# An eight-core decoder-layer kernel: the spread norm row is read from two PSUM banks, and the first transposes and the squares' output are placed elsewhere

## What was changed

GC and the tile norm_gb are gone; NM 1 to NM 7 read the spread norm row from PSUM banks 4 and 5. So that these banks stay untouched, the transposes of even tiles go to banks 6 and 7 (they went to 2 and 3) and those of odd tiles to banks 2 and 3 (they went to 4 and 5). The squares' output, which nothing reads, goes to an SBUF tile in place of banks 6 and 7; the first partition of that tile also receives the norm row at the start, so SQ 0 waits until the row has been copied out of it. The waits on GC's semaphore go, and the gates' matmuls, which use bank 6, wait on the low part of tile 6 in place of the last sum of squares.

```diff
@@ -123,7 +123,7 @@
 
 
 ORDER = """
-F F F NM0 F F F F GB Wl SQ0 F Wh F GC XT0 F F NM1 SQ1 F Wl F VN7:0 F Wh XT1 VN7:1 SQ2 NM2 NM3 SQ3 E VN3:0 XT2 E VN3:1 SQ4 NM4
+F F F NM0 F F F F GB Wl SQ0 F Wh F XT0 F F NM1 SQ1 F Wl F VN7:0 F Wh XT1 VN7:1 SQ2 NM2 NM3 SQ3 E VN3:0 XT2 E VN3:1 SQ4 NM4
     XT3 Wh E Wl VN4:0 NM5 SQ5 Wl Wh GW VN4:1 XT4 SQ6 E VN5:0 VN5:1 SQ7 NM6 NM7 XT5 Wl Wh Q0:0 Wl Wh VN6:0 E VN6:1 XT6 XT7 Wl Wh
     Wl Wh Q0:1 E Kslc.0:0 E Kslc.0:1 QE0 Kslc.1:0 E Wh QT0 Kslc.1:1 Wl VT:0 VT:1
 S0 E VTT N0 Ck.0:0 X0 Ck.1:0 VTE
...
@@ -315,6 +315,11 @@
 
         scores = ps[:, 2:4, :].rearrange("p b c -> p (b c)")
         turned = ps[:, 4:6, :].rearrange("p b c -> p (b c)")
+        spread = turned
+
+        def turn_bank(n):
+
+            return (6, 2)[n % 2]
 
 
         over_tokens, (xh, xl) = region([("over_h", [P, KT, T]), ("over_l", [P, KT, T])], [("xh", [P, KT, T], r32), ("xl", [P, KT, T], r32)])
...
@@ -333,12 +338,13 @@
                              ("out_row", [P, D])], kv_set(0))
         og_dil, x_own, final_gb, out_row = tail0[0:2], tail0[2], tail0[3], tail0[4]
         start, cmp_tmp, tail1, kv1 = region(
-            [(f"xt{i}", [P, D]) for i in range(3)] + [("norm_gb", [P, D]), ("xn0", [P, D]), ("xn1", [P, D])],
+            [(f"xt{i}", [P, D]) for i in range(3)] + [("squares", [P, D]), ("xn0", [P, D]), ("xn1", [P, D])],
             [("blocks", [P, 2, CMP_STRIDE // 2, NG * CP + 2]), ("w1", [P, 2, CMP_STRIDE // 2, 2 * DH]), ("gel", [DH, 3, NG * CP + 2]),
              ("hid", [DH, 2, NG * CP])],
             [("merged_h", [P, KT, P], r32), ("merged_l", [P, KT, P], r32), ("square", [P, D]), ("h_row", [P, D]), ("mix_dil", [P, 2, HALF])],
             kv_set(1))
-        xt, norm_gb, xn = start[0:3], start[3], start[4:6]
+        xt, squares, xn = start[0:3], start[3], start[4:6]
+        norm_row = squares[0:1, :]
         blocks, w1, gel, hid = cmp_tmp
         merged_h, merged_l, square, h_row, mix_dil = tail1
         wc_set, late = region(
...
@@ -580,16 +586,13 @@
                         pe.wait_ge(s_xn_half, 1)
                     else:
                         pe.wait_ge(s_xn, n + 1)
-                    if n == 1:
-
-                        pe.wait_ge(s_const, 1)
                     if n >= 2:
                         pe.wait_ge(s_xl, n - 1)
                     for k in range(KT):
                         if n == 0 and k == KT // 2:
                             last.then_inc(s_turn_half, 1)
                             pe.wait_ge(s_xn, 1)
-                        last = nc.tensor.transpose(ps[:, 2 + 2 * (n % 2) + k // 4, (k % 4) * P:(k % 4 + 1) * P],
+                        last = nc.tensor.transpose(ps[:, turn_bank(n) + k // 4, (k % 4) * P:(k % 4 + 1) * P],
                                                    xn[n % 2][:, k * P:(k + 1) * P], ident[:, :])
                     last.then_inc(s_turn, 1)
 
...
@@ -632,7 +635,7 @@
 
                                     if k == KT // 2:
                                         pe.wait_ge(s_gl, 1)
-                                        pe.wait_ge(s_sq, NT)
+                                        pe.wait_ge(s_xl, NT - 1)
                                     for m in (2 * k - KT, 2 * k - KT + 1):
 
                                         nc.tensor.matmul(ps[:, 6, 0:2 * NGATE], xh[:, m, OWN * P:T], wghl[:, m, :], start=(m == 0),
...
@@ -921,12 +924,15 @@
                 def square_sum(n):
 
                     act.wait_ge(s_x[n % 3], 16 * (n // 3 + 1))
-                    nc.scalar.activation(ps[:, 6:8, :].rearrange("p b c -> p (b c)"), xt[n % 3][:, :], ACT.Square,
+                    if n == 0:
+
+                        act.wait_ge(s_row, 2)
+                    nc.scalar.activation(squares[:, :], xt[n % 3][:, :], ACT.Square,
                                          accum_out=stat[:, 0, n:n + 1]).then_inc(s_sq, 1)
                     act.wait_ge(s_sq, n + 1)
                     nc.scalar.activation(stat[:, 1, n:n + 1], stat[:, 0, n:n + 1], ACT.Sqrt, scale=1.0 / D, bias=eps[:, :]).then_inc(s_rt, 1)
 
-                act.dma_start(norm_gb[0:1, :], norm_g.rearrange("(o d) -> o d", o=1)).then_inc(s_g, 16)
+                act.dma_start(norm_row, norm_g.rearrange("(o d) -> o d", o=1)).then_inc(s_g, 16)
 
                 for c in range(2):
                     act.dma_start(touched[:, 2 * c:2 * c + 2], w_chunks[c].rearrange("(a b) c -> a b c", b=8)[:, 0, 0:2]).then_inc(s_touch, 16)
...
@@ -938,18 +944,14 @@
                         cut_high(step[1])
                     elif step[0] == "SQ":
                         square_sum(step[1])
-                    elif step[0] == "GC":
-
-                        act.wait_ge(s_xn, 1)
-                        nc.scalar.activation(norm_gb[:, :], ps[:, 4:6, :].rearrange("p b c -> p (b c)"), ACT.Copy).then_inc(s_const, 1)
                     elif step[0] == "XT":
                         n = step[1]
-                        t, bank = TILE_ORDER[n], 2 + 2 * (n % 2)
+                        t, bank = TILE_ORDER[n], turn_bank(n)
                         if n == 0:
                             act.wait_ge(s_turn_half, 1)
-                            nc.scalar.activation(xh[:, 0:4, t * P:(t + 1) * P], ps[:, 2, :].rearrange("p (k t) -> p k t", t=P), ACT.Copy).then_inc(s_xh_half, 1)
+                            nc.scalar.activation(xh[:, 0:4, t * P:(t + 1) * P], ps[:, bank, :].rearrange("p (k t) -> p k t", t=P), ACT.Copy).then_inc(s_xh_half, 1)
                             act.wait_ge(s_turn, 1)
-                            nc.scalar.activation(xh[:, 4:8, t * P:(t + 1) * P], ps[:, 3, :].rearrange("p (k t) -> p k t", t=P), ACT.Copy).then_inc(s_xh, 1)
+                            nc.scalar.activation(xh[:, 4:8, t * P:(t + 1) * P], ps[:, bank + 1, :].rearrange("p (k t) -> p k t", t=P), ACT.Copy).then_inc(s_xh, 1)
                             continue
                         act.wait_ge(s_turn, n + 1)
                         nc.scalar.activation(xh[:, :, t * P:(t + 1) * P], ps[:, bank:bank + 2, :].rearrange("p b (k t) -> p (b k) t", t=P),
...
@@ -1155,11 +1157,9 @@
                             nc.vector.scalar_tensor_tensor(xn[0][:, cols], xt[0][:, cols], stat[:, 2, 0:1], ps[:, 4 + b, :],
                                                            ALU.mult, ALU.mult).then_inc(done, 1)
                         return
-                    if n == 1:
-                        dve.wait_ge(s_const, 1)
                     if n >= 2:
                         dve.wait_ge(s_turn, n - 1)
-                    nc.vector.scalar_tensor_tensor(xn[n % 2][:, :], xt[n % 3][:, :], stat[:, 2, n:n + 1], norm_gb[:, :],
+                    nc.vector.scalar_tensor_tensor(xn[n % 2][:, :], xt[n % 3][:, :], stat[:, 2, n:n + 1], spread,
                                                    ALU.mult, ALU.mult).then_inc(s_xn, 1)
 
                 nc.vector.memset(mix_nsa[:, 0, 0:P], 1.0).then_inc(s_ones, 1)
...
@@ -1168,9 +1168,9 @@
 
                 dve.wait_ge(s_g, 16)
                 dve.wait_ge(s_zero, 1)
-                nc.vector.tensor_copy(table[0:1, 0:HALF], norm_gb[0:1, 0:HALF]).then_inc(s_row, 1)
+                nc.vector.tensor_copy(table[0:1, 0:HALF], norm_row[:, 0:HALF]).then_inc(s_row, 1)
                 dve.wait_ge(s_zero_dve, 1)
-                nc.vector.tensor_copy(table[0:1, HALF:T], norm_gb[0:1, HALF:T]).then_inc(s_row, 1)
+                nc.vector.tensor_copy(table[0:1, HALF:T], norm_row[:, HALF:T]).then_inc(s_row, 1)
                 for step in SCHEDULE:
                     if step[0] == "Wl":
                         cut_low(step[1])
...
@@ -1178,11 +1178,11 @@
                         normed(step[1])
                     elif step[0] == "XT":
                         n = step[1]
-                        t, bank = TILE_ORDER[n], 2 + 2 * (n % 2)
+                        t, bank = TILE_ORDER[n], turn_bank(n)
                         if n == 0:
                             for k, high, low in ((0, s_xh_half, s_xl_half), (4, s_xh, s_xl)):
                                 dve.wait_ge(high, 1)
-                                nc.vector.tensor_tensor(xl[:, k:k + 4, t * P:(t + 1) * P], ps[:, 2 + k // 4, :].rearrange("p (k t) -> p k t", t=P),
+                                nc.vector.tensor_tensor(xl[:, k:k + 4, t * P:(t + 1) * P], ps[:, bank + k // 4, :].rearrange("p (k t) -> p k t", t=P),
                                                         xh[:, k:k + 4, t * P:(t + 1) * P].bitcast(f32), ALU.subtract).then_inc(low, 1)
                             continue
                         dve.wait_ge(s_xh, n + 1)
```

More of the change, by code:

```diff
@@ L271, in read_schedule @@
             steps.append((word, next(high if word == "Wh" else low)))
-        elif word in ("VTT", "VTE", "GW", "TB", "GB", "GC", "F"):
+        elif word in ("VTT", "VTE", "GW", "TB", "GB", "F"):
             steps.append((word,))
@@ L379, in program @@
         s_row, s_mask = sem("s_row"), sem("s_mask")
```

(4 more changed lines are left out.)

## The computation

```python
def rmsnorm(x, g):
    xf = x.astype(jnp.float32)
    y = xf * lax.rsqrt(jnp.mean(xf * xf, axis=-1, keepdims=True) + RMS_EPS)
    return (y * g.astype(jnp.float32)).astype(x.dtype)

def reference(x, norm_g, w_in, ...):
    h = x
    xn = rmsnorm(h, norm_g[0])
    # proj = xn @ w_in; sparse and dilated attention, gates, merge, output projection
    h = h + hybrid_layer(xn, w_in[0], ...)
    return rmsnorm(h, final_g)
```

## Where the time went without the edit

| | |
|---|---|
| time, median of 3 | 318.11 us (318.04 to 319.49) |
| span of the profiled execution | 321.3 us (cores 319.1 to 321.3) |
| PE busy | 308.9 us (96%) |
| PEld busy | 272.5 us (85%) |
| DVE busy | 222.1 us (69%) |
| ACT busy | 204.5 us (64%) |
| mean granted TensorE clock, core 1 | 0.964 |

### Profiler output for the unedited kernel

How to read it: one execution, slowest core, us unless ns; L and a number is a source line. 1 busy time by engine, 2 the same in 40 slices (tenths; PEclk the granted TensorE clock), 3 DMA queues, 4 the chain that set the end, 5 groups by cost and what they waited for, 6 DMA issues and landing times.

```text
span 321.3 us, 4860 instructions; the slowest of 8 cores (319.1 to 321.3 us)
## 1 busy us (share of the span) xinstructions
PE 308.9 (96%) x1825; PEld 272.5 (85%) x1825; DVE 222.1 (69%) x407; ACT 204.5 (64%) x341; POOL 42.7 (13%) x38
## 2 busy tenths in 40 slices
PE   7799999999999999999999999999999999999992
PEld 5689988889988888887999998889989898787771
DVE  2789942649978868978697656666441467796993
ACT  4789656644554655956765567879381487897742
POOL 1020500000000001000000244310043000643400
PEclk9999889999999999999999999999998899988987
DMA  7858691200401340314321452422433306999801
GB/s 185 292 166 294 201 283 44 65 3 0 133 25 42 99 142 5 131 66 141 122 72 61 135 195 56 143 66 67 131 83 115 131 18 194 300 289 307 267 1 65
DMA packets 16360, 41.24 MB, mean 128 GB/s; under 512 B 1665, under 2 KB 7969, under 8 KB 16210
## 3 DMA queue, kind: packets, MB, share of 16 engines
q1 hardware_dynamic: 14832, 37.03, 37.2%
q0 software_dynamic: 1008, 2.83, 2.9%
q10 hardware_dynamic: 498, 1.09, 1.1%
HBM read 40.42 MB, written 0.52 MB: 127 GB/s over the span
## 4 chain that ended last, share of the span: by engine, by line
PE 83%; DVE 7%; ACT 5%; DMA 2%; issue 2%; SPq 0%; ACTq 0%; DVEq 0%
PE ps L572 20%; PE ps L574 20%; PE ps L573 20%; PE ps L782 6%; PE ps L751 6%; PE ps L739 3%; PE ps L738 3%; PE ps L592 2%; DMA raw<-in_w_chunks 2%; DVE wl L1034 1%; DVE kb L1054 1%; ACT ka L878 1%; PE ps L695 1%; DVE pt L1245 1%; ACT prob L992 0%
## 5 line engine op out<-in xcount | busy, mean ns | idle before, releaser
L572 PE MATMUL ps<-wh,xh 128*128 128x256 f32 (+1 forms) x224 | 71.5, 319 | 1.5 <-DVE xl L1185 0.7
L573 PE MATMUL ps<-wl,xh 128*128 128x256 f32 (+1 forms) x224 | 70.1, 313 | 0.0
L574 PE MATMUL ps<-wh,xl 128*128 128x256 f32 (+1 forms) x224 | 70.1, 313 | 0.0
L847 ACT ACTIVATE wh<-raw 128x1024 fp32r<-128x1024 f32 x48 | 49.8, 1054 | 15.9 <-PE ps L574 15.1
L572 PE MATMUL ps<-xh,wh 128*128 128x512 f32 (+2 forms) x136 | 53.3, 392 | 0.0
L574 PE MATMUL ps<-xh,wl 128*128 128x512 f32 (+2 forms) x136 | 52.1, 383 | 0.0
L573 PE MATMUL ps<-xl,wh 128*128 128x512 f32 (+2 forms) x136 | 52.0, 383 | 0.0
L1034 DVE TENSOR_TENSOR wl<-raw,wh 128x1024 fp32r<-128x1024 f32 x39 | 48.5, 1249 | 2.3 <-ACT wh L847 2.0
L572 PEld LDWEIGHTS ps<-wh,xh 128*128 128x128 f32 x224 | 43.4, 194 | 4.4 <-DVE xl L1185 0.9
L574 PEld LDWEIGHTS ps<-wh,xl 128*128 128x128 f32 x224 | 43.4, 194 | 2.3
L573 PEld LDWEIGHTS ps<-wl,xh 128*128 128x128 f32 x224 | 43.5, 194 | 1.9
(11 more groups left out here) (212 smaller groups left out, 490.0 us busy)
## 6 DMA issues: line engine op xcount, KB each, us to landing
raw<-in_w_chunks SPq DMA_DIRECT2D x50, 512.0 KB, 4.1
xt<-in_x SPq DMA_DIRECT2D x8, 512.0 KB, 5.4
over_h<-in_w_chunks SPq DMA_DIRECT2D x6, 512.0 KB, 6.9
over_l<-in_w_chunks SPq DMA_DIRECT2D x6, 512.0 KB, 7.4
w<-in_w POOLq DMA_DIRECT2D x1, 1024.0 KB, 9.8
table<-in_tab_slc POOLq DMA_DIRECT2D x1, 512.0 KB, 4.7
table<-in_tab_dil ACTq DMA_DIRECT2D x1, 512.0 KB, 3.5
x_own<-in_x POOLq DMA_DIRECT2D x1, 512.0 KB, 4.8
```

Of the source, the lines that this page charges most:

```text
L572: nc.tensor.matmul(dst, lh, rh, start=first, stop=False, skip_group_check=True)
L573: nc.tensor.matmul(dst, lh, rl, start=False, stop=False, skip_group_check=True)
L574: return nc.tensor.matmul(dst, ll, rh, start=False, stop=last, skip_group_check=True)
L847: nc.scalar.activation(high, given, ACT.Copy).then_inc(s_wh, 1)
```

## Expected

The prediction took a ScalarE and VectorE chain, not TensorE, to bound the first 20 us, with PE dense after its early waits. Removing the copy gains 0.8 us, additions almost nothing: 318.1 - 0.8 = 317.3 us, range 316.4 to 318.5.

## Timing with the edit

Change in run time: +1.4%.

The changed kernel took 323.15 us (median), the kernel before 318.11 us. The ratio is 1.0137, with a 95% interval of 1.0109 to 1.0164: slower by 1.4%, where 317.3 us and no change beyond half a per cent had been forecast. In one of the four executions of the changed kernel (343.24 us), and later in one of the kernel with its gates in bank 5 (353.82 us), the cores of one die ran at a clearly lower clock; these two count in the medians but not in the ratios, so 1.0137 goes with 322.48 us, the median of the other three.

The account below looks back on a forecast made before the run.

Parts of the forecast that it names:

- the gain at the start: First 20 us: tile 1's square sum, norm multiply, transpose and low part move forward, passing 0.8 us to PE.
- the new waits are met long before: Waits added by the change: claimed met long before they are needed, so nothing was added for them.
- The prediction's case for slower: All seven multiplies grow by 0.13 us (0.9 us) and VectorE delays PE: 319.0 us; no chance of its own given.
- VectorE's delay: VectorE, taken as full from 28 to 37 us, hands further delay to PE; no separate size given.
- the removed copy of 0.91 us: Norm row copy directly ahead of the first high parts, said to hold the early chain for 0.91 us.
- the square sum and the multiply of tile 1: Early tile 1 work, claimed to move forward by most of the copy, limited by VectorE's later free time: 0.8 us.
- The first projection: Near the start: gains only about 0.2 us, since VectorE is busy with the weights' low part until 11.2 us.
- reads from PSUM cost nothing: Norm multiplies: a full multiply reading the norm row from PSUM should stay near 1.28 us.
- The feared 0.13 us each: Norm multiplies: at worst each grows by 0.13 us reading PSUM, two of them on the early chain.
- The squares written to SBUF: Squares' output moved to SBUF: claimed to cost nothing.

## Looking back

### Why the prediction was wrong: one wait, and what the clock did behind it

**The main cause.** The gates' matmuls write PSUM bank 6, into which the change had moved the transposes of the even tiles, so they now had to wait until VectorE had made the low part of tile 6. PE stood for 1.6 us, somewhere between 36.7 and 40.1 us, on all eight cores. Behind this wait the granted clock of TensorE fell from 1.00 to 0.50 (from 2.4 to 1.2 GHz) on five of eight cores, for 3.4 or 6.8 us. Half of 6.8 us is 3.4 us; with the wait of 1.6 us that is 5.0 us, and the gain at the start gives about 0.8 us of it back. That makes an estimate of 4.2 us on the slowest core, where the ratio of 1.0137 makes 4.4 us of 318.1. The wait alone, added to the kernel before, made it slower by 1.7% (323.67 us against 318.21). The change without this wait, with the gates in another bank, was faster than the kernel before by 0.3% (317.43 us).

**The step that failed: "the new waits are met long before".** The prediction put the new waits at nothing, without the time at which each would be met. The trace of the kernel before could have told (core 1: start us, us, engine, line, operation; L638 is the gates' first matmul, L1189 the low part of tile 6):

```profile
39.44 1.21 DVE L1189 TENSOR_TENSOR xl<-ps,xh 128x1024 fp32r<-128x1024 f32 x1
...
39.70 0.19 PE L638 MATMUL ps<-wghl,xh 128*128 128x48 f32 x1
```

The second half of the first query projection begins right after the last transposes, and the gates' matmuls stand behind its first three matmuls. VectorE was full until 41.8 us, not only from 28 to 37 us as the prediction has it. The old condition, the last sum of squares, was met at 33 us; the new one hangs on the end of VectorE's queue and would have come at about 40.6 us, some 0.9 us after the gates' matmuls started. PE was slowed there by the clock of 0.81 in that profile; in the later trace of the same kernel, at 1.00, the gates' matmuls start at 39.06 us and tile 6's low part ends at about 40.8. A wait that moves from an early event to a late one is part of the sum, and the prediction had it at nought: it was worth 1.6 us by itself.

**What was missing altogether: the price of a standing PE in the clock.** The prediction's case for slower had longer multiplies and ended at 319.0 us. That is 318.1 plus the 0.9 us of the multiplies, with the gain of 0.8 us left out of the sum; with it the case comes to 318.2 us and whatever VectorE's delay adds. It had no case in which 1.6 us of waiting costs 5. That the fall of the clock follows from PE standing, and not from the chip or from the moment, is shown by fillers: with the wait left in and twelve filler matmuls ahead of it, useful work began about one us later than the wait required, and yet the kernel took 319.91 us (1.0056 of the kernel before, 1.0034 to 1.0078) where the changed kernel had a ratio of 1.0137 and the wait alone, on the same chip as the fillers, 1.0171; and no core fell behind the wait. The Trainium skill, in TensorE: Matmul & The Clock Gate, Part 1: The HAM clock gate (the "warmup" mystery), says that the clock is gated by how busy the array has recently been, with 1.2 GHz as the idle state and 2.4 GHz as the busy one. The traces agree: 0.50 of full speed behind the wait on five cores of eight, 1.00 on all eight where it was filled.

**What was right: the start.** The prediction took 0.8 us for the removed copy of 0.91 us. With the wait out of the way the gain is 0.8 us by the medians (318.21 to 317.43 us) and 0.8 us by the mean span of the cores (315.4 to 314.6 us). The multiply of tile 1 started 0.8 us earlier on the mean of the eight cores (12.4 to 11.6 us), so the gain came through the square sum and the multiply of tile 1, as predicted. The first projection gained little, since VectorE's low part of the weights holds it back: from the start of the weights' high part to its first matmul it took 3.2 us before and 3.0 us after, on the slowest core of each. On one core (core 3) the landing of tile 1 was the next limit: its square sum waited for the transfer until 10.75 us.

**What was right: reads from PSUM cost nothing.** A 128x1024 multiply with one operand in PSUM took 1.281 us, with both in SBUF 1.285 us. The feared 0.13 us each did not come; that the two half multiplies took 1.41 us together (0.745 us each in the kernel before, their records overlapping) fits a fixed start paid twice. The Trainium skill, in VectorE: DVE Perf Modes, section "Why PSUM operands drop a tier", gives float32 work with a PSUM operand the plain rate of one element per cycle, and its table of perf modes gives that rate to a tensor_tensor of float32 from SBUF too. The multiply here is another operation with two tensor operands; its two measured times agree with one rate for both. The squares written to SBUF took 1.05 us in place of 1.03, off the path that matters.

**What stays open.** Why the same wait of 1.6 us brought the clock down on some cores and not on others, and for 3.4, 6.8 or 10.2 us, was not tested. Nor does the length of a stop alone decide it: at the start of the kernels, waits of 1.8 us (twice) and 2.1 us were followed by 3.4 us at 0.50, while core 6 of the changed kernel waited 1.6 and then 1.9 us before 12.1 us and kept 1.00.

### What to carry to other kernels

When a buffer is moved to free another, list every later user of the new place and ask of each wait not only whether it is correct but when its event falls; read that off the timeline of the engine that raises it, above all where this engine is full. A wait of the engine that bounds the kernel must be priced with what the clock does afterwards: here 1.6 us of standing cost about 5 us on the slowest cores. If such a wait cannot be avoided, work that keeps the matmul engine busy through it can be the cheaper choice, even useless work (319.91 us with it, 323.67 us with the bare wait in the kernel before). Not waiting, by taking a bank that is free anyway, was better by a further 2.5 us, of which about 1 us is the part of the fillers that outlasted the wait.

### What the runs showed of the hardware that was not expected

A stop of TensorE of only 1.6 us, with dense work before and after it, was followed 0.6 to 2.2 us after its end by a fall of the granted clock to 0.50, on five of eight cores of one kernel and six of eight of another (there 1.8 us long on one core). Near this place it never fell in the traces without this stop, nor where fillers covered it. The stretches at 0.50 came in lengths of 3.4, 6.8 and 10.2 us. Once it had fallen, PE was busy without a break (2.00 of each 2.00 us from 42 to 48 us on core 6 of the changed kernel) and the clock stayed down all the same until the stretch ended.

The granted clock of 0.81 that the first profile of the kernel before shows from 34 us on was absent when the same kernel ran on another occasion (1.00 from 34 to 61 us). The Trainium skill, in TensorE: Matmul & The Clock Gate, in its note on the peak-current limiter (Part 1), gives 13/16, which is 0.8125, as a third state under dense matmuls on several cores of a die; the first trace agrees in size, and the later traces of this case do not show it at all. So two profiles of one kernel can differ by far more than a change of one us (321.3 and 316.6 us here), and the clock's stretches have to be compared before any spans are.
